# Two decoder layers on one core: the attention output projections as seven block products

## The diff under test

Both output projections are computed as seven products of half blocks (256 of the tokens' rows by 512 by 512), so 168 matmuls for each layer instead of 192. The sums of the heads' halves on the left side are made by VectorE as each head comes, from a raw copy by ScalarE, and split into high and low parts; the weight differences on the right side are 8 more folds. The 30 folds take turns in three buffers, every two chunks. Partial results are merged by VectorE. At boundaries 1 and 3 tiles 0 and 1 are now finished ahead of tiles 2 and 3, in the order of boundary 2. The first matmuls behind the boundary are as before:

The diff, cut to its core:

```diff
+OUT_PRODUCTS = ((True, T3), (False, W11), (True, T2), (True, T1), (True, T4), (False, W22), (False, W21))
-FOLDS = 11
-FOLD_FROM = (0, 7, 15, 22)
-FOLD_EVERY = (6, 5, 5)
+KH = KT // 2
+FOLDS = ((True, 0, KH), (False, 0, FH), (True, 1, KH), (False, 1, FH))
+FOLD_FROM = (0, 10, 20, 30)
 def fold_used(g, store):
-    return FOLD_BASE[phase] + 1 + FOLD_EVERY[phase] * (g - FOLD_FROM[phase]) // 2 + (4 if store else 0)
+    return FOLD_BASE[phase] + 1 + 2 * (g - FOLD_FROM[phase]) + (4 if store else 0)
...
 # ScalarE
             def head_high(hd):
+                layer, place = hd // KT, hd % KT
                 act.wait_ge(head_done, hd + 1)
                 nc.scalar.activation(h_hi[:, hd % KT, :], ps[:, 5 + 2 * (hd % 2), :], ACT.Copy).then_inc(head_hi, 1)
+                if place < KH:
+                    nc.scalar.activation(head_raw[layer][:, place, :], ps[:, 5 + 2 * (hd % 2), :],
+                                         ACT.Copy).then_inc(raw_copied, 1)
+                if place:
+                    side_highs(hd - 1)
+            def side_highs(hd):
+                for n in (S3_,) if place < KH else (S2_, S1_, S4_):
+                    act.wait_ge(head_summed, sums_of_heads(hd) - (n == S2_))
+                    nc.scalar.activation(side_r[layer][n][:, k, 0, :], side_raw[layer][n][:, k, 1, :],
+                                         ACT.Copy).then_inc(out_hi, 1)
+            def project_out(layer, c0, c1):
+                side_highs(KT * layer + KT - 1)
+                highs(c1, c0 + 10)
+                act.wait_ge(chunk_used, c0 + 4)
+                for t in range(2):
+                    nc.scalar.activation(work[:, t, :], ps[:, 4 + 2 * t, :], ACT.Copy).then_inc(first_copied, 1)
+                highs(c0 + 10, c0 + 14)
+                half_squares(2 * layer + 1, (0, 1))
...
 # VectorE
             def head_low(hd):
                 vec.wait_ge(head_hi, hd + 1)
+                if hd % KT < KH:
+                    vec.wait_ge(raw_copied, KH * (hd // KT) + hd % KT + 1)
                 nc.vector.tensor_tensor(h_lo[:, hd % KT, :], ...)
+                head_sums(hd)
+                if hd % KT:
+                    side_lows(hd - 1)
+            def head_sums(hd):
+                if place < KH:
+                    nc.vector.tensor_tensor(s3, bank[:, 2 * P:SEQ], raw[:, k, 0:2 * P], ALU.subtract).then_inc(head_summed, 1)
+                    return
+                nc.vector.tensor_tensor(s1, bank[:, 0:2 * P], raw[:, k, 0:2 * P], ALU.add).then_inc(head_summed, 1)
+                vec.wait_ge(head_summed, n - 2)
+                nc.vector.tensor_tensor(s2, s1, raw[:, k, 2 * P:SEQ], ALU.subtract).then_inc(head_summed, 1)
+                vec.wait_ge(head_summed, n - 1)
+                nc.vector.tensor_tensor(s4, bank[:, 2 * P:SEQ], s2, ALU.subtract).then_inc(head_summed, 1)
+            def side_lows(hd):
+                for i, n in enumerate((S3_,) if place < KH else (S2_, S1_, S4_)):
+                    vec.wait_ge(out_hi, ...)
+                    nc.vector.tensor_tensor(side_r[layer][n][:, k, 1, :], side_raw[layer][n][:, k, 1, :],
+                                            side_r[layer][n][:, k, 0, :].bitcast(F32), ALU.subtract).then_inc(out_ready, 1)
             def boundary(b):
-                if b in (1, 3):
-                    half_scale(b)
-                post(b, 0)
                 if b == 2:
+                    post(b, 0)
                     post(b, 1)
                 pre(b, 0)
+                pre(b, 1)
                 if b != 2:
-                    post(b, 1)
-                pre(b, 1)
+                    half_scale(b, (2, 3))
                 turned_low(b, 0)
                 post(b, 2)
                 turned_low(b, 1)
...
 # TensorE
-            def project_out(b, c0, head0):
-                def ready(k):
-                    pe.wait_ge(head_ready, head0 + k + 1)
-                row_chunk(c0, 0, KT, halves[0], (3,)).then_inc(chunk_used, 1)
-                rows(c0 + 1, 3, KT, halves[0], ready=ready, k0=2)
-                last_rows(b, 0, KT, halves[1])
+            def project_out(b, layer, end):
+                def product(n):
+                    for i in range(2):
+                        out_part(layer, n, i, (0, 1)).then_inc(chunk_used, 1)
+                seen = 20 * layer
+                out_part(layer, 0, 1, (1,)).then_inc(chunk_used, 1)
+                pe.wait_ge(probs_t_ready, end)
+                product(1)
+                pe.wait_ge(probs, end)
+                product(2)
+                pe.wait_ge(head_summed, 16 * (layer + 1))
+                pe.wait_ge(head_ready, KT * (layer + 1))
+                product(3)
+                pe.wait_ge(merged, seen + 4)
+                product(4)
+                pe.wait_ge(merged, seen + 6)
+                product(5)
+                pe.wait_ge(first_copied, 4 * layer + 2)
+                for i in range(2):
+                    last = out_part(layer, 6, i, (0,))
+                last.then_inc(y_done, 1)
+                out_part(layer, 6, 0, (1,)).then_inc(chunk_used, 1)
+                turn(b, 0)
+                out_part(layer, 6, 1, (1,)).then_inc(chunk_used, 1)
+                turn(b, 1)
```

More of the change, by code:

```diff
@@ L92, with fold_part, folds_before @@
 PRODUCTS = ((False, W11), (True, T2), (True, T1), (True, T3), (False, W22), (True, T4), (False, W21))
+OUT_PRODUCTS = ((True, T3), (False, W11), (True, T2), (True, T1), (True, T4), (False, W22), (False, W21))
 PIECES = ((0, 4), (4, 8), (8, FH))
-FOLDS = 11
-FOLD_FROM = (0, 7, 15, 22)
+KH = KT // 2
+FOLDS = ((True, 0, KH), (False, 0, FH), (True, 1, KH), (False, 1, FH))
+FOLD_FROM = (0, 10, 20, 30)
 FOLD_BASE = (0, FIN0, FIN1)
-FOLD_EVERY = (6, 5, 5)
+def fold_part(g):
+    for of_out, layer, n in FOLDS:
+        if g < n:
+            return of_out, layer, g
+        g -= n
+def folds_before(of_out, layer):
+    n = 0
+    for one_of_out, one_layer, parts in FOLDS:
+        n += parts
+        if (one_of_out, one_layer) == (of_out, layer):
+            return n
 def fold_phase(g):
@@ L207, in build @@
         prod_r = arena("prod_r", [P, 8, FH, 2 * P], 0, F32R)
-        stages = [[arena(f"stage_{phase}_{side}", [P, 4, SEQ], at + 8 * side) for side in range(2)]
-                  for phase, at in enumerate((40, 66, 66))]
+        stage_at = lambda g: (((40, 24 if g < 7 else 80, 48), (66, 74, 82), (66, 74, 82))[fold_phase(g)])[g % 3]
+        stages = {}
+        for g in range(FOLD_FROM[3]):
+            if stage_at(g) not in stages:
+                stages[stage_at(g)] = arena(f"stage_{stage_at(g)}", [P, 4, SEQ], stage_at(g))
+        out_rows = arena("out_rows", [P, TILES, DIM], 74)
+        head_raw, side_raw, side_r = [], [], []
+        for layer, (raw_at_kib, side_kib) in enumerate(((0, (8, 32, 48, 16)), (0, (16, 8, 24, 48)))):
+            head_raw.append(arena(f"head_raw{layer}", [P, KH, SEQ], raw_at_kib))
+            side_raw.append([arena(f"side_raw{layer}{n}", [P, KH, 2, 2 * P], at) for n, at in enumerate(side_kib)])
+            side_r.append([arena(f"side_r{layer}{n}", [P, KH, 2, 2 * P], at, F32R) for n, at in enumerate(side_kib)])
+        S3_, S1_, S2_, S4_ = range(4)
         x = sb("x", [P, TILES, DIM])
@@ L283, in build @@
             sem(n) for n in ("silu_done", "product_done", "product_hi", "product_ready"))
-        fold_landed = [sem(f"fold_landed{side}") for side in range(2)]
-        fold_stored = [sem(f"fold_stored{side}") for side in range(2)]
+        fold_landed = [sem(f"fold_landed{side}") for side in range(3)]
+        fold_stored = [sem(f"fold_stored{side}") for side in range(3)]
+        raw_copied, head_summed, out_hi, out_ready = (
+            sem(n) for n in ("raw_copied", "head_summed", "out_hi", "out_ready"))
         folded, vec_lo = sem("folded"), sem("vec_lo")
@@ L354, in _ @@
                     sp.wait_ge(chunk_used, c + 1 - RING)
-                at = fout(c)
-                if at is None:
-                    source = weights[c if c < FOUT0 else c - 42]
-                else:
[L359 to L364, removed]
+                at, out_at = fout(c), out_chunk_of(c)
@@ new lines, in _ @@
+                if out_at:
+                    layer, n, i = out_at
+                    of, scratch, (folded_t, which) = fold_o, fold_ot, OUT_PRODUCTS[n]
+                elif at:
+                    layer, n, i = at
+                    of, scratch, (folded_t, which) = fold_w, fold_t, PRODUCTS[n]
+                if out_at or at:
+                    if folded_t:
+                        for side in range(3):
+                            sp.wait_ge(fold_stored[side], 16 * folds_until(folds_before(bool(out_at), layer), side))
+                    source = (scratch.ap() if folded_t else of)[layer, which][:, i * CHUNK:i * CHUNK + width(c)]
+                else:
+                    source = weights[c - sum(14 * (c >= o) for o in OUTS) - 42 * (c >= FOUT0)]
@@ L369, in _ @@
                     if not store:
-                        if g >= 2:
```

(106 more changed lines are left out.)

193 lines of the change are left out of this document (102 added, 91 removed).

## What the kernel has to compute

```python
def even_mixer(h, w_in, gn_w, w_out, rel_bias, pos):
    proj = h @ w_in
    ...
    ret = head_group_norm(ret, gn_w) * jax.nn.silu(rg.astype(jnp.float32))
    mob = merge_heads(moba_attention(...))
    cat = jnp.concatenate([ret, mob], axis=-1).astype(h.dtype)
    return cat @ w_out            # (512, 1024) @ (1024, 1024)

def odd_mixer(h, w_in, b_forget, w_out):
    ...
    o = forgetting_attention(...)
    return merge_heads(o).astype(h.dtype) @ w_out

def swiglu(h, w_in, w_out):
    gu = h @ w_in
    g, u = jnp.split(gu, [FFN_HIDDEN], axis=-1)
    return (jax.nn.silu(g) * u) @ w_out

for layer in range(DEPTH):
    hn = rms_norm(x, norm_mix_pre[layer])
    m = even_mixer(...) if layer % 2 == 0 else odd_mixer(...)
    x = x + rms_norm(m, norm_mix_post[layer])
    hn = rms_norm(x, norm_ffn_pre[layer])
    x = x + rms_norm(swiglu(hn, ffn_w_in[layer], ffn_w_out[layer]), norm_ffn_post[layer])
```

## Where the time went without the edit

| what | value |
|---|---|
| median time | 1175.76 us |
| the profiled execution | 1176.21 us, span 1174.4 us |
| granted clock of TensorE | 0.999 |
| TensorE matmuls busy | 1163.5 us (99% of the span), 5434 of them |
| VectorE, ScalarE, GpSimd busy | 666.5, 447.5, 474.6 us |
| all waits of TensorE | 4.9 us for the first load, 0.4 us once for `h_lo` |
| GpSimd, low part of a chunk of 128x1024 | 2.4 us in the output projection |
| moved by DMA | 187.33 MB, mean 160 GB/s |

### Its profile

How to read it: one execution, slowest core, us unless ns; L and a number is a source line. 1 busy time by engine, 2 the same in 40 slices (tenths; PEclk the granted TensorE clock), 3 DMA queues, 4 the chain that set the end, 5 groups by cost and what they waited for, 6 DMA issues and landing times.

```text
span 1174.4 us, 13836 instructions
## 1 busy us (share of the span) xinstructions
PE 1163.5 (99%) x5434; PEld 963.9 (82%) x5434; DVE 666.5 (57%) x823; ACT 447.5 (38%) x681; POOL 474.6 (40%) x268
## 2 busy tenths in 40 slices
PE   8999999999999999999999999999999999999998
PEld 6888887898888888888888888778988888888886
DVE  3684247155655556577456835834465535656673
ACT  5212246453222222275553333644422322225642
POOL 4744442636445445200467443023645444530004
PEclk9999999999999999999999999999999999999999
DMA  7787502336767223366663342012567632225663
GB/s 276 264 270 263 197 19 72 109 108 241 267 238 236 91 93 104 98 188 193 198 263 126 108 151 101 19 55 73 197 236 247 232 108 89 93 95 156 195 195 118
DMA packets 63283, 187.33 MB, mean 160 GB/s; under 512 B 5075, under 2 KB 5331, under 8 KB 62848
## 3 DMA queue, kind: packets, MB, share of 16 engines
q1 hardware_dynamic: 59320, 173.38, 44.2%
q10 hardware_dynamic: 3912, 13.27, 3.4%
HBM read 161.44 MB, written 26.50 MB: 160 GB/s over the span
## 4 chain that ended last, share of the span: by engine, by line
PE 99%; DMA 0%; DVE 0%; ACT 0%; DVEq 0%; POOLq 0%; issue 0%; POOL 0%
PE ps L1328 30%; PE ps L1330 30%; PE ps L1329 30%; PE ps L1593 2%; PE ps L1559 2%; PE ps L1365 1%; PE ps L1577 1%; PE ps L1605 0%; DMA ident<-ident_in 0%; PE ps L1695 0%; PE ps L1673 0%; PE ps L1557 0%; PE ps L1698 0%; PE ps L1685 0%; PE ps L1556 0%; PE ps L1711 0%
## 5 line engine op out<-in xcount | busy, mean ns | idle before, releaser
L392 POOL TENSOR_TENSOR w_lo<-w_raw,w_hi 128x1024 fp32r<-128x1024 f32 (+1 forms) x179 | 433.3, 2432 | 613.6 <-ACT w_hi L518 611.9
L1328 PE MATMUL ps<-h_hi,w_hi 128*128 128x512 f32 (+1 forms) x1008 | 383.4, 380 | 0.0
L1330 PE MATMUL ps<-h_hi,w_lo 128*128 128x512 f32 (+1 forms) x1008 | 382.0, 379 | 0.0
L1329 PE MATMUL ps<-h_lo,w_hi 128*128 128x512 f32 (+1 forms) x1008 | 382.0, 379 | 0.0
L518 ACT ACTIVATE w_hi<-w_raw 128x1024 fp32r<-128x1024 f32 x240 | 244.9, 1031 | 304.1 <-DMA w_raw<-weights 229.7
L1328 PEld LDWEIGHTS ps<-h_hi,w_hi 128*128 128x128 f32 x1008 | 189.6, 188 | 35.9 <-issue 0.5
L1329 PEld LDWEIGHTS ps<-h_lo,w_hi 128*128 128x128 f32 x1008 | 189.6, 188 | 35.6 <-issue 0.2
L1330 PEld LDWEIGHTS ps<-h_hi,w_lo 128*128 128x128 f32 x1008 | 189.6, 188 | 35.6
L1036 DVE TENSOR_TENSOR prod<-work,ps 128x512 f32<-128x512 f32 x44 | 30.3, 688 | 194.7 <-ACT work L685 194.7
L685 ACT ACTIVATE work<-ps 128x512 f32<-128x512 f32 x44 | 26.3, 598 | 252.8 <-PE ps L1330 252.8
L1330 PE MATMUL ps<-w_hi,prod_r 128*128 128x512 f32 x308 | 119.8, 389 | 0.0
(11 more groups left out here) (152 smaller groups left out, 1228.2 us busy)
## 6 DMA issues: line engine op xcount, KB each, us to landing
w_raw<-weights SPq DMA_DIRECT2D x156, 512.0 KB, 3.3
stage<-fold_w SPq DMA_DIRECT2D x22, 1024.0 KB, 6.4
fold_t<-stage SPq DMA_DIRECT2D x22, 1024.0 KB, 5.0
w_raw<-fold_t SPq DMA_DIRECT2D x40, 512.0 KB, 4.3
w_raw<-fold_w SPq DMA_DIRECT2D x30, 512.0 KB, 4.1
x<-x_in SPq DMA_DIRECT2D x4, 512.0 KB, 6.4
gain_post<-norms ACTq DMA_DIRECT2D x4, 512.0 KB, 3.9
w_raw<-fold_t SPq DMA_DIRECT2D x8, 256.0 KB, 3.1
```

Source lines behind the costliest of these rows:

```text
L392: nc.gpsimd.tensor_tensor(w_lo[:, c % RING, 0:n], w_raw[:, c % RING, 0:n], w_hi[:, c % RING, 0:n].bitcast(F32), ALU.subtract).then_inc(lo_ ...
L1328: mm(to, held[0], moved[0], start=start, stop=False, skip_group_check=more)
L1329: mm(to, held[0], moved[1], start=False, stop=False, skip_group_check=more)
L1330: return mm(to, held[1], moved[0], start=False, stop=stop, skip_group_check=more)
```

## Timing with the edit

| | before | after |
|---|---|---|
| median of 4 runs | 1175.92 us | 1187.37 us |
| range | 1175.68 to 1176.12 | 1186.36 to 1187.56 |
| span of the profiled execution | 1174.4 us | 1185.5 us |
| granted clock of TensorE, mean | 0.999 | 0.995 |
| VectorE, ScalarE, GpSimd busy | 666.5, 447.5, 474.6 us | 712.2, 474.4, 508.3 us |

The account below looks back on a forecast made before the run. TensorE was taken to set the time, so removed matmuls and new waits count in full: 1175.8 - 11 + 10 + 5 + 1 = 1181 us; predicted 1180 us, range 1171 to 1187 us, slower at 0.65.

Parts of the forecast that it names:

- The saving: Output projections of both layers: 48 fewer TensorE matmuls, starting 0.23 us apart, save 11 us.
- The folds: First phase and FFNs: the three extra folds and the denser ones should hide, costing nothing.
- The boundaries: Boundaries 1 and 3: 4 us idle TensorE behind tile 1's transposes, 1 us more before tile 3's; 10 us for both.
- GpSimd in layer 0: Layer 0: GpSimd, at 2.4 us per chunk's low part against 2.7 us of matmuls, may cost 1 us.
- The attentions: FoX and MoBA attentions: VectorE's added sums and low parts of the heads lose 3 and 2 us, 5 us together.
- the absorption: FoX attention: idle time and the lead of the probabilities take about 2 of the 5 us of added VectorE work.
- The count: FoX attention: about eleven added VectorE operations, sums and low parts of the heads, fall inside it.
- Their price: FoX attention: each added VectorE operation on 256 columns takes 0.42 us, 5 us for about eleven.
- where VectorE is freer: MoBA attention: VectorE has more room but gets more of the added operations; 2 us lost.

## Looking back

### Why the prediction had the direction right and the size too small

**Main cause.** The change takes 48 matmuls out of the two attention output projections, which saves 10.9 us, and gives back 22 us. Of these, 14.6 us go at boundaries 1 and 3. There tile 1's transposes now come behind the last product, and from them to tile 3's TensorE has only some 7.8 us of its own work; before, it was busy for all of the 11.7 us between the two. The updates, norms and roundings of tiles 1 to 3, which follow one another on VectorE, ScalarE and GpSimd, take 12.0 us from the same start at boundary 3 and 13.0 at boundary 1. An order of this kind is enough for a loss: in the old kernel, with nothing else changed, moving tile 1's transposes behind the last product made it 6.6 us slower (1182.50 us). That the same 6.6 us are part of the 14.6 is inferred, not shown. The other 7.8 us go in the two attentions, where VectorE, idle for 0.19 us in a period of 5.43 in FoX, now sums the heads and forms their low parts as well. With those operations on 8 of 256 columns the kernel took 1182.32 us, 5.05 us less.

**The saving: right.** Predicted 11 us. The pitch of the projection's matmuls did not change (0.2275 us), so 48 of them are 10.9 us.

**The folds: right.** The prediction said that the added folds hide. They do: between 30 and 120 us the DMA moved 320 GB/s where it had moved 260, and TensorE was busy all 90.00 us in both kernels. From boundary 1 to boundary 2 the time was 336.77 us, before it was 336.83.

**The boundaries: the step that failed most.** The prediction gave each boundary 4 us of idle time behind tile 1's transposes and 1 us before tile 3's, 10 us in all, and 1 us to GpSimd in layer 0. Measured were 14.6 us. The idle time behind tile 1 was well sized, 4.26 and 3.25 us. Before tile 3 there was no wait. Two terms were missing or too small.

- Boundary 1 waits 2.06 us for tile 0's normed rows, where the prediction put 1 us for GpSimd in layer 0. When ScalarE gave GpSimd its first weights earlier, this wait fell to 1.0 us, but the kernel, at 1186.60 us, gained only 0.8 us.
- A wait of TensorE was counted as only as long as it was; the clock was put at nothing, without a reason. But behind the waits of 4.26 and 3.25 us the granted clock was 0.50, the lower of its two levels (1.2 and 2.4 GHz), and 24 and 16 matmuls started 0.21 us apart instead of 0.12: about 4 us more. (The Trainium skill, page "TensorE: Matmul & The Clock Gate", section "Part 1: The HAM clock gate (the "warmup" mystery)", says that the throttled state is the default and that activity releases it; by that rule, the trace agrees: the matmuls resumed at 255.75 us at 0.50, and from 262 to 266 us the clock was 1.00.)

Idle time (9.6 us, of which 2.06 stand where the prediction had none) and low clock (4 us) make 13.6 of the 14.6 us, and yet this is not what the parts are worth. With matmuls of no use filling the gap behind tile 1's transposes the kernel took 1185.39 us: only 2.0 us came back. The chain of the other engines says why. Tile 3's normed rows were ready 12.0 us after tile 1's transposes began at boundary 3 and 13.0 us at boundary 1, and TensorE came to them after 12.5 and 14.6 us. Only the 0.5 and 1.6 us beyond the chain could be won with the clock at full speed; with the gap filled TensorE waited 0.92 us for tile 3 at boundary 3, where the rows were ready after 12.0 us again. The rest of the idle time and of the low clock in that stretch is the way in which TensorE spends the time until the chain ends.

By the trace, then, the chain beyond TensorE's own 7.8 us takes about 9.4 us of the 14.6 at the two boundaries, the low clock beyond the chain 2.1 and the wait for tile 0 2.06; about 1 us stays open. The prediction's 10 us agree with the chain; what it lacked is the low clock and half of tile 0's wait. No run has measured what a shorter chain is worth: one that cut VectorE's part of it for tiles 2 and 3 to 8 columns also moved a GpSimd operation next to the chain's last link, and took 1181.59 us where the same kernel without that edit took 1179.00.

**The attentions: undersized.** The prediction had 5 us: 3 in FoX, after 2 us of absorption by idle time and lead, and 2 in MoBA, "where VectorE is freer". Measured were 4.1 and 3.7 us. In FoX the step that failed is the absorption. The count was right: eleven of the operations stand in front of VectorE's work on the attention's last scores. Their price was too high, 0.42 us each where VectorE's starts are 0.33 us apart, or 0.45 where one needs the result of the last. So they come to 3.9 us, and the loss was 4.1: nothing was absorbed. VectorE's idle time was no slack that could take the new work: it waits for another engine each time, and it rose from 0.19 to 0.26 us a head while the period went from 5.43 to 6.17 us. With the sums on 8 columns the period was 5.65 us, and the loss fell to 1.2 us in FoX and 1.9 in MoBA. What is behind this rest, ScalarE's copy of each head or the order of the work, stays open. In MoBA 23 such operations, some 7.6 us at 0.33 us each, cost 3.7 us; so about half was absorbed, less than the prediction took for granted.

**The sum.** -10.9 + 14.6 + 7.8 - 0.4 for the rest is 11.1 us between the spans, and 11.4 us between the medians. The prediction had -11 + 10 + 5 + 1, so it missed 3.6 us at the boundaries and 2.8 in the attentions. With narrowed sums, filled gaps and earlier weights in one kernel the time was 1179.00 us, still 3.3 us above the kernel before that ran beside it. So even with these three costs cut, the saving did not come through.

### What to carry to other kernels

Before moving an operation of the bottleneck engine to the end of a stage, add up the work that this engine still has behind it and the chain on the other engines that starts with it; where the chain is longer, the difference is lost at each such place, here 6.6 us at two boundaries for one moved group of transposes. A gap on TensorE can take the clock with it, but fill it in a test before pricing that: where a chain stands behind the gap, only what lies beyond the chain comes back, here 2.0 us where the low clock had stretched the matmuls by about 4. And an engine with 0.2 us idle in a period of 5.4 had no room here: trading matmuls of 0.23 us on TensorE for operations of 0.33 us on it can lose outright.

### What the runs showed of the hardware

- The same wait of TensorE was followed by a low clock of different length, or by none. Behind 4.26 us the clock was 0.50 for 24 matmuls of 256 columns in the changed kernel and for 14 behind 4.25 us in the run with earlier weights; behind 3.25 and 3.24 us for 16 and 24. A wait of 2.37 us in the old kernel with the moved transposes was followed by 0.50 at boundary 1 and by 1.00 at boundary 3. A wait of 2.06 us was followed by a clock of 0.57 (249 to 253 us) in the run with the filled gaps and by 1.00 (249 to 251.5 us) in the changed kernel.
- VectorE's scaling of 128x1024 from two SBUF operands took 1.29 us alone and 3.32 us when a GpSimd low part of 2.37 us had begun 0.12 us before it. (The Trainium skill, page "SBUF — State Buffer", section "SBUF: two separate sides", says that such a VectorE operation and a GpSimd operation reading SBUF share a pair of ports, which whoever starts first holds for its whole instruction; by that rule, the trace agrees.)
- A VectorE operation on 8 fp32 columns takes 0.16 us but only 0.07 us from start to start; on 256 columns 0.41 and 0.33 us. For an engine that is full, the distance of the starts is the price.
